# A list of the experts that the second routing pass names more than once, made on chip

### What is the reference?

```python
def peer(x, w_q, sub_keys, expert_u, expert_v):
    ...
    q = (xt @ w_q).reshape(T, P_HEADS, 2, P_HALF)
    s = jnp.einsum('thcd,ckd->thck', q, sub_keys).astype(jnp.float32)
    v1, i1 = lax.top_k(s[:, :, 0], P_TOPK)
    v2, i2 = lax.top_k(s[:, :, 1], P_TOPK)
    cand = (v1[..., :, None] + v2[..., None, :]).reshape(T, P_HEADS, P_TOPK * P_TOPK)
    best, pos = lax.top_k(cand, P_TOPK)
    e_idx = (jnp.take_along_axis(i1, pos // P_TOPK, axis=-1) * P_KEYS
             + jnp.take_along_axis(i2, pos % P_TOPK, axis=-1))
    g = jax.nn.softmax(best, axis=-1)
    ...
        u = expert_u[eb]
        act = jax.nn.gelu(jnp.einsum('thkd,td->thk', u, xb).astype(jnp.float32), approximate=False)
        return jnp.einsum('thk,thkd->td', (gb * act).astype(xb.dtype), expert_v[eb])
```

### Which lines change?

Only pass 1 is treated anew. A table of 128 x 128 counts is made by sixteen products of 0/1 matrices; the experts with a count of two or more are numbered by a scan along the rows, and up to 256 of them (`LISTED`) go into a list. Their rows of u and v are fetched in two gathers each (`list u`, `list v`). A slot whose expert is listed gets an index out of range in its own gathers of u and v. The listed rows of u are turned on TensorE and multiplied with all tokens; the slots look their dot up by a 0/1 product, and the weights of the slots are summed for each listed expert by another. The comparison of all names with each other, the counts and the merge of the weights are no longer done in pass 1. The names are now kept as 16-bit integers, also in pass 0, and there are 13 gather buffers. Some semaphores of earlier stages are joined. The core of the diff:

```diff
+LISTS = 2
+LISTED = LISTS * P
...
-            names = sb(merging, "names", [P, TOP * P])
+            names = sb(merging, "names", [P, TOP * P], U16)
...
-        gather_buf = free_early + [raw[:, u % RAW, :] for u in last_units] + [yx_buf[:], x2[:]]
+        gather_buf = free_early + [raw[:, u % RAW, :] for u in last_units] + [x2[:]]
...
+        gather_kind = [(kind, 0, k) for kind in "uv" for k in range(TOP)]
+        gather_kind += [("list u", 1, n) for n in range(LISTS)] + [("u", 1, k) for k in range(TOP)]
+        gather_kind += [("v", 1, k) for k in range(TOP // 2)] + [("list v", 1, n) for n in range(LISTS)]
+        gather_kind += [("v", 1, k) for k in range(TOP // 2, TOP)]
...
+                if kind == "u" and k % (TOP // 2) == 0:
+                    if a == 0:
+                        pool.wait_ge(idx_ready, k // (TOP // 2) + 1)
+                    else:
+                        pool.wait_ge(flagged, 2 * (k // (TOP // 2)) + 1)
+                if kind == "list u" and k == 0:
+                    pool.wait_ge(listed, 1)
...
+                    elif before == "list u":
+                        pool.wait_ge(u_turned_mm, 4 * gather_kind[m - NB][2] + 4)
...
+            weigh(1)
+            act.wait_ge(merge_turned, 4)
+            names_out(1)
+            for n in range(LISTS):
+                for q in range(4):
+                    act.wait_ge(u_turned_mm, 4 * n + q + 1)
+                    act.activation(u_turned[:, n, q * BLK:(q + 1) * BLK], PS[:, 4 + q, :], ACT.Copy).then_inc(u_turned_sb, 1)
+            for h in range(2):
+                gelu(1, h)
+                for g in range(2 * h, 2 * h + 2):
+                    act.wait_ge(w_turned, g + 1)
+                    act.activation(spread[:, 1, 4 * g:4 * g + 4, :].rearrange("p k t -> p (k t)"), PS[:, 4 + g, 0:4 * OWN], ACT.Copy
+                                   ).then_inc(w_spread, 1)
...
+            def table():
+
+                pe.wait_ge(list_set, 3)
+                for k in range(TOP):
+                    mm = pe.matmul(PS[:, 3, 0:PK], hot_a[:, k, :], hot_b[:, k, :], start=(k == 0), stop=(k == TOP - 1))
+                mm.then_inc(list_mm, 1)
...
+            def offsets():
+
+                pe.wait_ge(list_set, 4)
+                pe.matmul(PS[:, 3, PK:PK + 2], upto[:, 0, :], running[:, PK - 2:PK], start=True, stop=True).then_inc(list_mm, 1)
...
+            def list_out():
+
+                pe.wait_ge(listed, 1)
+                for n in range(LISTS):
+                    mm = pe.matmul(PS[:, 2, n * P:(n + 1) * P], list_name[:, n:n + 1].to_broadcast([P, P]), ident, start=True, stop=True)
+                mm.then_inc(list_mm, 1)
+
+            def place_all():
+
+                pe.wait_ge(flagged, 4)
+                for k in range(TOP):
+                    mm = pe.matmul(PS[:, 1, 2 * k:2 * k + 2], rotated(ident_twice, k), choice[:, 1, k, :], start=True, stop=True)
+                mm.then_inc(placed_all, 1)
+
+            def list_products():
+
+                pe.wait_ge(names_sb, 8)
+                for n in range(LISTS):
+                    pe.wait_ge(*landed("list u", 1, n))
+                    for q in range(4):
+                        if n:
+                            pe.wait_ge(u_turned_sb, 4 * (n - 1) + q + 1)
+                        for i in range(4):
+                            mm = pe.transpose(PS[:, 4 + q, i * P:(i + 1) * P],
+                                              gather_buf[gather_kind.index(("list u", 1, n)) % NB][:, (4 * q + i) * P:(4 * q + i + 1) * P],
+                                              ident)
+                        mm.then_inc(u_turned_mm, 1)
+                for n in range(LISTS):
+                    for kc in range(KC):
+                        if kc % 4 == 0:
+                            pe.wait_ge(u_turned_sb, 4 * n + kc // 4 + 1)
+                        mm = pe.matmul(PS[:, 3, n * 2 * OWN:(n + 1) * 2 * OWN], u_turned[:, n, kc * P:(kc + 1) * P],
+                                       xw_t[:, kc, :].bitcast(F32), start=(kc == 0), stop=(kc == KC - 1))
+                    mm.then_inc(lookup_mm, 1)
+
+            def look():
+
+                pe.wait_ge(lookup_set, LISTS + 1)
+                for g in range(4):
+                    for k in range(4 * g, 4 * g + 4):
+                        for n in range(LISTS):
+                            mm = pe.matmul(PS[:, 4 + g, (k % 4) * PARTS * OWN:(k % 4 + 1) * PARTS * OWN],
+                                           list_mask[:, n, k * P:(k + 1) * P], prod_piece[:, n].rearrange("p c t -> p (c t)"),
+                                           start=(n == 0), stop=(n == LISTS - 1))
+                    mm.then_inc(lookup_mm, 1)
+
+            def list_merge(h):
+
+                pe.wait_ge(parts_set, 3 + h)
+                for k in range(8 * h, 8 * h + 8):
+                    for n in range(LISTS):
+                        mm = pe.matmul(PS[:, 2, n * PARTS * OWN:(n + 1) * PARTS * OWN], slot_mask[h][:, k % 8, n * P:(n + 1) * P],
+                                       parts[:, k, :], start=(k == 0 and n == 0), stop=(k == TOP - 1 and n == LISTS - 1))
+                mm.then_inc(list_merge_mm, 1)
+
+            def turn_weights(g):
+
+                pe.wait_ge(weights_set, g // 2 + 1)
+                pe.wait_ge(act_set, g // 2 + 1)
+                for k in range(4 * g, 4 * g + 4):
+                    mm = pe.matmul(PS[:, 4 + g, (k % 4) * OWN:(k % 4 + 1) * OWN], rotated(ident_twice, k), w_diag[:, k, :],
+                                   start=True, stop=True)
+                mm.then_inc(w_turned, 1)
...
+            values(0, 0)
+            table()
+            offsets()
+            row_of_each()
+            list_out()
+            values(0, 1)
+            merge(0, 2)
+            merge(0, 3)
+            turn_merged(0, 2)
+            turn_merged(0, 3)
+            values(0, 2)
+            values(0, 3)
+            name_columns(1)
+            place_all()
+            list_products()
+            look()
+            list_merge(0)
+            turn_weights(0)
+            turn_weights(1)
+            values(1, 0)
+            values(1, 1)
+            list_merge(1)
+            turn_weights(2)
+            turn_weights(3)
+            pe.wait_ge(weights_set, 3)
+            for n in range(LISTS):
+                value(list_spread[:, n, :], "list v", 1, n)
+            values(1, 2)
+            values(1, 3)
...
+            def hot():
+
+                dve.wait_ge(tables_set, 3)
+                for c, out in ((0, hot_a[:]), (1, hot_b[:])):
+                    dve.tensor_tensor(out, hk[:, c, :].unsqueeze(2).to_broadcast([P, TOP, PK]),
+                                      iota_k.unsqueeze(1).to_broadcast([P, TOP, PK]), ALU.is_equal).then_inc(list_set, 1)
+
+            def count_up():
+
+                dve.wait_ge(list_mm, 2)
+                step(dve.tensor_scalar(often, PS[:, 3, 0:PK], 2.0, None, ALU.is_ge))
+                dve.tensor_tensor_scan(running, ones, often, 0.0, ALU.mult, ALU.add).then_inc(list_set, 1)
+                dve.wait_ge(list_set, 4)
+                dve.tensor_copy(scan_row[:, 0:PK], running)
+                dve.wait_ge(list_mm, 3)
+                dve.tensor_copy(row_to, PS[:, 3, PK + 1:PK + 2])
+                step(dve.tensor_tensor(row_from, PS[:, 3, PK + 1:PK + 2], running[:, PK - 1:PK], ALU.subtract))
+                dve.tensor_copy(scan_row[:, PK + 1:PK + 2], row_from)
+                step(dve.tensor_scalar(past_row, place_no[:], row_to, None, ALU.is_ge))
+                dve.scalar_tensor_tensor(in_row, place_no[:], row_from, past_row, ALU.is_ge, ALU.subtract).then_inc(list_set, 1)
+
+            def write_list():
+
+                dve.wait_ge(list_mm, 4)
+                each = PS[:, 3, ROW_AT:ROW_AT + LISTS * ROW_STEP].rearrange("p (n c) -> p n c", n=LISTS)
+                step(dve.tensor_tensor(left_in_row, place_col, each[:, :, PK + 1], ALU.subtract))
+                for n in range(LISTS):
+                    ins = dve.tensor_scalar((often, running)[n], each[:, n, 0:PK], left_in_row[:, n:n + 1], None, ALU.is_le, ALU.add,
+                                            accum_out=second[:, n:n + 1])
+                step(ins)
+                step(dve.scalar_tensor_tensor(list_first, each[:, :, PK], float(PK), second, ALU.mult, ALU.add))
+                dve.tensor_scalar(list_name, list_first, float(EXPERTS), None, ALU.add)
+                dve.tensor_scalar(list_idx, list_first, float(EXPERTS), None, ALU.add).then_inc(listed, 1)
+
+            def find_listed(h):
+
+                half = slice(8 * h, 8 * h + 8)
+                if h == 0:
+                    dve.wait_ge(list_mm, 5)
+                    step(dve.tensor_copy(list_rows, PS[:, 2, 0:LISTED]))
+                for k in range(8 * h, 8 * h + 8):
+                    ins = dve.tensor_scalar(slot_mask[h][:, k % 8, :], list_rows, name[:, 1, k:k + 1], None, ALU.is_equal, ALU.add,
```

(169 more changed lines are left out.)

172 lines of the change are left out of this document (103 added, 69 removed).

### What does the profiler show before the change?

The page is one execution under the profiler, slowest core; times in us unless marked ns, Lnnn a source line. Parts: engine busy times, 40 slices in busy tenths (PEclk is TensorE's granted clock), DMA queues, the critical chain, the costliest instruction groups (busy, mean ns, idle before and its releaser), DMA issues.

```text
span 716.9 us, 8253 instructions; the slowest of 8 cores (703.1 to 716.9 us)
## 1 busy us (share of the span) xinstructions
PE 584.0 (81%) x2752; PEld 398.1 (56%) x2752; DVE 589.6 (82%) x856; ACT 467.7 (65%) x661; POOL 130.6 (18%) x88
## 2 busy tenths in 40 slices
PE   2799999999979998999988997999749246644776
PEld 2667788888857765768874454433325233323422
DVE  4999787787798999989979887888698999489910
ACT  3887967677776888888868776777546831255201
POOL 1000000010010000000010000000046377398830
PEclk9999888888877999999978989999959657785579
DMA  8999999989999999999999999999999999999995
GB/s 272 342 336 344 344 338 325 305 288 309 328 296 301 332 334 348 339 343 333 341 332 347 340 337 346 341 337 347 332 343 336 346 327 325 342 344 341 334 320 204
DMA packets 33640, 235.16 MB, mean 328 GB/s; under 512 B 4815, under 2 KB 4831, under 8 KB 5031
## 3 DMA queue, kind: packets, MB, share of 16 engines
q1 hardware_dynamic: 24048, 174.34, 72.3%
q0 software_dynamic: 9392, 60.25, 24.7%
q10 hardware_dynamic: 160, 0.07, 0.1%
HBM read 241.78 MB, written 0.26 MB: 338 GB/s over the span
## 4 chain that ended last, share of the span: by engine, by line
PE 39%; DVE 25%; DMA 20%; issue 7%; ACT 5%; POOL 3%; POOLq 0%; DVEq 0%; SPq 0%; ACTq 0%
DMA raw<-in_units 12%; DVE wlo L1122 9%; PE PS L778 6%; PE PS L779 6%; PE PS L788 4%; PE PS L833 4%; DVE raw L1478 3%; PE PS L789 3%; DMA raw<-in_expert_v,vidx 3%; DMA raw<-in_expert_u,eidx 3%; ACT whi L474 3%; PE PS L773 3%; PE PS L775 3%; PE PS L774 3%; DVE same L1531 2%
## 5 line engine op out<-in xcount | busy, mean ns | idle before, releaser
L1122 DVE TENSOR_TENSOR wlo<-raw,whi 128x1024 fp32r<-128x1024 f32 x328 | 387.6, 1227 | 51.5 <-ACT whi L474 20.6
L474 ACT ACTIVATE whi<-raw 128x1024 fp32r<-128x1024 f32 x328 | 335.4, 1053 | 107.5 <-PE PS L775 32.4
L778 PE MATMUL PS<-whi,xt 128*128 128x512 f32 x288 | 127.0, 441 | 8.7 <-DVE wlo L1122 8.7
L779 PE MATMUL PS<-wlo,xt 128*128 128x512 f32 x288 | 120.9, 420 | 0.0
L778 PEld LDWEIGHTS PS<-whi,xt 128*128 128x128 f32 x288 | 59.8, 208 | 27.0 <-DVE wlo L1122 10.1
L779 PEld LDWEIGHTS PS<-wlo,xt 128*128 128x128 f32 x288 | 59.9, 208 | 9.5
L788 PE MATMUL PS<-whi,heads_t 128*64 128x512 f32 x128 | 57.7, 451 | 2.5 <-DVE wlo L1122 2.4
L789 PE MATMUL PS<-wlo,heads_t 128*64 128x512 f32 x128 | 54.1, 423 | 0.0
L833 PEld LDWEIGHTS PS<-const,ev 128*128 128x128 f32 (+1 forms) x272 | 37.4, 206 | 21.3 <-ACT ev L569 12.0
L445 POOL DMA_INDIRECT gx<-in_expert_u,eidx x8 | 20.0, 2494 | 159.6 <-DVE eidx L1441 157.7
L833 PE MATMUL PS<-const,ev 64*128 64x32 f32 (+2 forms) x272 | 38.4, 286 | 11.9 <-ACT ev L569 8.6
(11 more groups left out here) (299 smaller groups left out, 930.5 us busy)
## 6 DMA issues: line engine op xcount, KB each, us to landing
raw<-in_units SPq DMA_DIRECT2D x164, 1024.0 KB, 10.4
xs<-in_x_seq SPq DMA_DIRECT2D x2, 1024.0 KB, 8.1
x<-in_x_own POOLq DMA_DIRECT2D x1, 256.0 KB, 7.4
raw<-in_expert_v,vidx POOLq DMA_INDIRECT x16, 13.4
out<-ev SPq DMA_DIRECT2D x1, 256.0 KB, 2.1
raw<-in_expert_u,eidx POOLq DMA_INDIRECT x15, 17.9
wg<-in_w_if POOLq DMA_DIRECT2D x1, 128.0 KB, 8.2
subk<-in_subk POOLq DMA_DIRECT2D x1, 128.0 KB, 6.6
```

Source lines behind the costliest of these rows:

```text
L474: act.activation(whi[:, u % HI, :], raw[:, n % RAW, (u % 2) * HW:(u % 2 + 1) * HW], ACT.Copy).then_inc(hi_made, 1)
L778: pe.matmul(PS[:, b % 2, :], x, vh, start=first, stop=False)
L779: mm = pe.matmul(PS[:, b % 2, :], x, vl, start=False, stop=last)
L1122: dve.tensor_tensor(wlo[:, u % LO, :], raw[:, n % RAW, (u % 2) * HW:(u % 2 + 1) * HW], whi[:, u % HI, :].bitcast(F32), ALU.subtract).then_ ...
```

### How fast was the old version?

| | before |
|---|---|
| time, median of 3 runs | 720.45 us (719.49 to 725.97) |
| time of the profiled execution | 719.03 us |
| its span, slowest core (core 5) | 716.9 us |
| spans of the cores | 703.1 to 716.9 us |
| TensorE busy | 584.0 us, 81% |
| VectorE busy | 589.6 us, 82% |
| ScalarE busy | 467.7 us, 65% |
| GpSimd busy | 130.6 us, 18% |
| DMA | 235.16 MB, mean 328 GB/s |

### Faster or slower?

Change in run time: +1.6%.

| | before | after |
|---|---|---|
| time, median | 719.97 us (4 runs, 716.05 to 725.97) | 732.93 us (4 runs, 729.24 to 737.31) |
| ratio to before, 95% interval | | 1.0161 (1.0095 to 1.0226) |
| profiled execution, its slowest span | 719.03 us, 716.9 us (core 5) | 729.24 us, 727.5 us (core 0) |
| mean of the eight spans | 711.1 us | 721.5 us |
| software DMA queue, core 0 | 62.49 MB | 60.25 MB |

What follows compares the result with a forecast made beforehand. The prediction took gathers to bind the kernel from 540 us on. Minus 11 us of bytes, plus 5 to 9 us of dry DMA engines, plus 4 to 7 us for late buffers came to about zero: 720 us, range 708 to 734.

Steps and rivals of the forecast that it cites:

- What bounds the stage: From 540 us on, gathers bind the kernel: DMA engines at nine tenths or more, both passes ending on a late-landing gather.
- The bytes: Second pass's u rows: leaving out repeats saves 3.7 MB, which at 338 GB/s removes 11 us of transfer.
- DMA engines dry at the start of the second pass, 5 to 9 us: Start of second pass: making the list delays first weights and u issues about 9 us, beyond v's backlog; adds 5 to 9 us.
- Buffers that late dots free late, 4 to 7 us: Second pass, six dots on: VectorE, free at 660 us, waits for list products until near 667; late buffers add 4 to 7 us.
- The strongest way to the other side: List ready under the backlog, products early: most of the 11 us remains, time 711 us; faster by over 1% given 0.29.

### Why was the prediction wrong?

The forecast was 720 us, with no change as the likeliest and a range of 708 to 734. The time of 732.93 us is inside the range, but the kernel is slower by 1.6%, and the interval of the ratio (1.0095 to 1.0226) leaves no room for an equal time. The sum had three terms: 11 us less for bytes, 5 to 9 us more for idle DMA engines, 4 to 7 us more for late buffers. Each is judged here.

**What bounds the stage: right.** The forecast said that the gathers bind the kernel from 540 us on. They do: the DMA share is 1.00 from 620 to 700 us on core 0 of the changed kernel. (One of its two lines was misread: the wait of 21.35 us on a gather of u, at 613.58 us, lies within the second pass and is not the end of the first.) In the kernel before with the new order of VectorE's work and 13 buffers, 14.1 us more of idle DMA time made the mean span 12.3 us longer.

**The bytes: right in kind, too large.** The forecast took 3.7 MB and 11 us off the rows of u, as half of what the comparison of names saves on v in both passes. The queue moved 2.2 to 3.0 MB less, 2.6 on the mean, worth 7.7 us. A row left out is a packet of 4 bytes in the trace, so they can be counted. In the kernel before, the second pass leaves out 3.6 MB of v on the mean of the cores (2.3 on core 0), so the half was a good guess. With the list it leaves out 3.1 MB of u, but also only 3.1 of v: the list holds 256 experts at most, and the repeats of others are fetched again. That is 0.5 MB for u, and 0.5 for v, which the forecast put at nothing.

**DMA engines dry at the start of the second pass, 5 to 9 us: this is the step that failed.** The forecast let the backlog of v (gathers issued but not yet landed) last as long as before, and looked for the gap behind it, near 625 us, where the list is ready late. It costed what the list adds to VectorE, and not whom its place in the queue holds up. In the trace VectorE starts the thirteenth dot only behind that work, though its rows need no wait. The change puts the second routing (10 us) and the two 0/1 matrices (4.4 us) in front of dots 13 to 16 of the first pass, whose rows lie ready and whose buffers the tenth to thirteenth gathers of v need. GpSimd waited 15.9 us for the thirteenth dot, and 3.7 and 2.4 us more before the next two gathers, as more steps of the list stand between these dots. The backlog was used up by about 590 us (on core 0 the DMA share is 0.99 from 585 to 590 us and 0.03 from 595 to 600), and 16.4 us of DMA time went unused on the mean of the cores.

**That is the main cause.** The kernel before, given only this order (the second routing and two comparisons of equal size ahead of dots 13 to 16, with 13 buffers), took 727.7 us, ratio 1.0157, against 1.0161 for the whole change, which fetches less. With 13 buffers alone it kept its time within the interval (1.0032, 0.9974 to 1.0090). The changed kernel with dots 13 to 16 put back in front had the ratio 0.9978: the order is worth 1.8% there, some 13 us.

**Buffers that late dots free late, 4 to 7 us: did not come.** The forecast let VectorE come to the list's products at 660 us, behind six dots, and stop there until they end at 667. In the trace of core 0 it comes at 655.6 us and waits 0.99 us, as the products end at 656.6. They took 12.8 us in place of 15.4 and began at 643.9. With three quarters of transposes and products left out the two lowest times were 727.73 and 728.51 us, against 729.24 and 730.06 with them. That these 4 to 7 us did not come made up for a part of what the idle time cost more than was forecast; this is luck.

**The strongest way to the other side** was a list ready under the backlog, with 711 us. Putting the dots first comes nearest to it, and its time does not differ from before (ratio 0.9978, 0.9925 to 1.0031): the list is then ready too late, and 8.7 us of idle DMA time stand against the 7.7 us of bytes.

The account closes but for a few us: 16.4 us of idle time less 0.6 of before, less 7.7 of bytes, is 8.1 us, and the mean span grew by 10.4 us, from 711.1 to 721.5. A part of the rest is a lower rate at a full share, 1.8 us on core 0 (see below); the remainder is open.

A gain was seen beside the list. Names as 16-bit integers make the comparisons of the first pass faster: 128x1920 took 1.21 to 1.26 us on cores 0 and 5, and takes 0.71 to 0.72. The Trainium skill, "VectorE: DVE Perf Modes", section "The perf-mode tier table", gives 693 ns for `tensor_scalar` on 2048 elements of bf16 and 1227 ns on fp32; the traces, where the names are 16-bit integers, come near with 0.71 to 0.72 us on 1920 elements. What it did to the time of the kernel was not tested alone.

### What carries over to other kernels?

Where transfers bind a stage and their buffers are used in turn, the instruction that frees the next buffer is on the critical path even if its engine seems to have time: put new work behind it, not in front. To cost added work on an engine, ask which queued instructions it delays and which transfers wait for these, and compare that delay with the transfers still in flight. Compare bytes core by core, since the slowest cores of two runs need not be the same.

### What did the runs show of the hardware?

A gather costs the same number of packets whatever rows it leaves out. Before, the software queue counts 9392 packets on each of the eight cores, for 59.56 to 62.49 MB. The change adds four gathers and 576 packets, 144 for each, again the same on all cores. The rows left out show as small packets, here on the DMA line of core 0 over the whole span, before:

```profile
DMA packets 33641, 237.41 MB, mean 333 GB/s; under 512 B 4542, under 2 KB 4558, under 8 KB 4758
```

and after:

```profile
DMA packets 34219, 235.20 MB, mean 323 GB/s; under 512 B 5391, under 2 KB 5407, under 8 KB 5607
```

There are 849 more packets under 512 bytes. They cost next to nothing. In the trace of core 0 such a packet holds 4 bytes and takes 9 ns of a DMA engine on the mean, and a row of 8 KB takes 309 ns on the median. From 640 to 700 us the changed kernel has 1162 packets of 4 bytes beside 2456 rows, and the kernel before 609 beside 2439, at 336 GB/s with a share of 1.00 and 334 with 0.99.

A full share does not always mean the same rate. From 620 to 640 us on core 0 the share is 1.00 at 315 GB/s, and it was 1.00 at 346 GB/s before; over 20 us that is 0.6 MB, or 1.8 us. The lowest rate is in the first half:

```profile
620.00:630.00 10.00, 5.83 (x33) 1.99 (x36) 1.23 (x10) 3.13 (x11) 4.33 (x5) 0.69 0.99 303
```

Rows left out are not the reason, as there are next to none in that stretch (52 packets of 4 bytes beside 368 rows, and a gather with all its rows has 16 beside 128). What lowers the rate there is open.

The rate at a full share was 331 to 346 GB/s in the windows of the kernel before. The Trainium skill, "DMA: Bandwidth & Descriptors", section "Specifications", puts the HBM limit of one core at about 358 GB/s; these windows lie 3 to 8% below it.
